# A hybrid encoder layer on eight cores: constants on other queues, the attention bias copied inside SBUF, own tokens kept on the chip

## The chip, the cores and the metric

The kernel runs on 8 cores of one Trainium2 chip. Each core works on its own 64 of the 512 tokens, without talking to the others. The metric is the device time of one execution in microseconds, that of the slowest core. Lower is better.

## What is computed

One layer (DEPTH is 1) of width 1024 on 512 tokens, all in float32. Cut to what matters here:

```python
h = rmsnorm(x, norm1_w)
gates, z, xbc, dt_raw, q, k, v, u = split(h @ w_in)
y_ssd  = ssd_mixer(z, xbc, dt_raw, ...)             # conv of 4 taps, chunked scan
y_att  = swa_sink_attention(q, k, v, sinks, rel_bias)
y_pool = pool_mixer(u, pool_w, pool_scale)          # trailing means of 2, 4, 8, 16 tokens
merged = g_ssd*(y_ssd@w_up_ssd) + g_att*(y_att@w_up_attn) + g_pool*(y_pool@w_up_pool)
x = x + merged @ w_out
h = rmsnorm(x, norm2_w)
x = x + square(relu(h @ w_mlp_in)) @ w_mlp_out
return rmsnorm(x, final_norm_w)
```

In the attention a query sees 192 keys, and its score for head h gets `rel_bias[bucket(key - query), h]`, keys before the sequence are masked, and each head has a sink in its softmax. The pooling divides by the number of tokens in the window: `(c[t] - c[t-w]) / min(t+1, w) - u[t]`.

## The kernel before, in words

**Weights.** All large weights stand in one array `wstream` of 71 loads of 1 MB (128 partitions x 8 KB), in the order of use. SyncE (SP) issues them one after the other on its DMA queue (`load_w`, L384 to L399) into a ring of 11 slots, and later six more slots. Before load n is issued SP waits until the slot that it takes is free: `FREED[n]` says by which earlier load. Load 12 waits for the slot of load 1 (`lo_ready`), load 22 for that of load 11. Loads of one queue are worked off in order. The last two loads are issued in four blocks each (L416 to L419). Ahead of all stand load 0 in two parts and `xw`, the 2 MB of the core's window of tokens (`x_raw`, L382).

**Small inputs** come on the queue of GpSimd (Pool, L429 to L452). First the unit matrix `eye`, `relb`, `onehot`, `rows`; after the last part of x seven constants (`grps`, `later`, `upto`, `tokmask`, `kmask`, `rcnt`, `poolw`). `kmask` (the mask of the keys) and `rcnt` (one over the pooling counts) are spread over 128 partitions by the host. ScalarE (ACT) issues two more, `vecs` and `wdt` (L905, L906).

**The bias** of the attention. TensorE (PE) makes the row of 256 relative distances for each of 8 heads (L559), ACT copies it to `relv_sb`, 8 partitions x 256 (L932, `rel_ready`). Pool writes each row 64 times into a scratch tensor in device memory, `rel_dram` (L439, two transfers of 256 KB), waits for both, and reads it back with a row step that is one shorter (L445, two transfers of 192 KB): so partition q of `bias` gets the row shifted by q. VectorE (DVE) adds the mask of the keys to it (L1213) and works out the scores with it (L1219) once PE has them (L621, `att_s`). Then come maximum, exponent and the normalised `probs`, which PE transposes (L630, L632).

**The end of the layer.** When PE is done with L732, Pool loads the own tokens `xtok` and the row of the final norm, spread over 64 partitions (L450, L451, 4 transfers of 128 KB). DVE adds `xtok_sb` to the product with `w_out` (L1346), PE transposes the sum for the MLP (L774). After the MLP DVE adds (L1369), multiplies with `nf_sb` (L1372), ACT and DVE scale, SP stores.

**The order of the work** on each engine is written out by hand, as PE's row of `features`, `mid` and `side` calls. `side_pair` (L479) multiplies two loads side by side for 64 tokens, `features` (L500 to L502) makes 128 features for 512 tokens in three products of split numbers, ACT and DVE split the weights (L880 `hi`, L1091 `lo`), and `down` (L832) is the second product of the MLP.

Of the kernel before, what the change touches and what calls it, by code (L numbers as in the profile page):

```python
# [19 lines left out]
F32 = mybir.dt.float32  # L20
# [46 lines left out]
N_CONST = 7  # L67
# [111 lines left out]
R_DTB, R_ALOG, R_ALL = 0, HEADS, 2 * HEADS  # L179
# [20 lines left out]
def build(nc, xw, xtok, wstream, wdt, vecs, grps, rows, nfrow, relb, onehot, poolw, eye, later, upto, tokmask, kmask, rcnt,  # L200
          out):
    rel_dram = nc.dram_tensor("rel_scratch", (AH, OWN, RELS), F32, kind="Internal").ap()

    with ExitStack() as ctx:
# [68 lines left out]
        xtok_sb, nf_sb = r.put("xtok_sb", [PANEL]), r.put("nf_sb", [PANEL])  # L273
# [15 lines left out]
        bias = put("bias", [AI, BAND])  # L289
# [4 lines left out]
        eye_sb, later_sb, upto_sb, pair_eye = put("eye_sb", [P]), put("later_sb", [P]), put("upto_sb", [OWN]), put("pair_eye", [P])  # L294
        ones, eps = put("ones", [P]), put("eps", [1])
        vec, grp, row = put("vec", [V_ALL]), put("grp", [G_ALL]), put("row", [R_ALL])
        relb_sb = put("relb_sb", [AH])
        poolw_sb, rcnt_sb = put("poolw_sb", [POOLS, P]), put("rcnt_sb", [POOLS, OWN])
        mask_sb, kmask_sb = put("mask_sb", [TOK_TILES + 1]), put("kmask_sb", [BAND])
# [18 lines left out]
        POOL_UP_BANK, MERGED_BANK, X2_BANK, HID_BANK, MLP_BANK, SUM_BANK = 5, 2, 6, 2, 4, 5  # L318
# [4 lines left out]
        def sems(*names):  # L323
# [9 lines left out]
        vec_loaded, wdt_loaded, eye_loaded, const_loaded, rel_loaded, rel_stored, bias_loaded, last_loaded = sems(  # L333
            "vec_loaded", "wdt_loaded", "eye_loaded", "const_loaded", "rel_loaded", "rel_stored", "bias_loaded", "last_loaded")
# [25 lines left out]
        hid_tp, hid_done, half_ps = sems("hid_tp", "hid_done", "half_ps")  # L360
# [18 lines left out]
        def _(sp):  # L379
# [47 lines left out]
        @block.gpsimd  # L427
        def _(pool):
            pool.dma_start(eye_sb[:], eye).then_inc(eye_loaded, 16)  # L429
            pool.dma_start(relb_sb[0:32, :], relb).then_inc(rel_loaded, 16)  # L430
            pool.dma_start(onehot_sb[0:32, :], onehot).then_inc(rel_loaded, 16)
            pool.dma_start(row[0:1, :], rows).then_inc(rel_loaded, 16)
            pool.wait_ge(x_loaded[-1], 16)
            for buffer, source in [(grp, grps), (later_sb, later), (upto_sb, upto), (mask_sb, tokmask), (kmask_sb, kmask), (rcnt_sb, rcnt), (poolw_sb, poolw)]:
                pool.dma_start(buffer[:], source).then_inc(const_loaded, 16)

            pool.wait_ge(rel_ready, 1)
            for c in range(2):
                pool.dma_start(rel_dram[:, c * OWN // 2:(c + 1) * OWN // 2], spread(relv_sb, 0, [[0, OWN // 2], [1, RELS]], 0, AH))\  # L439
                    .then_inc(rel_stored, 16)  # L440
            pool.wait_ge(rel_stored, 32)
            for g in range(AG):
                source = bass.AP(rel_dram.tensor, rel_dram.offset + AI * g * OWN * RELS + OWN - 1,
                                 [[RELS - 1, OWN], [OWN * RELS, AI], [1, BAND]])
                pool.dma_start(bias[g * OWN:(g + 1) * OWN], source).then_inc(bias_loaded, 16)  # L445

            pool.wait_ge(own_ps, 1)
            for c in range(2):
                side = slice(c * OWN, (c + 1) * OWN)
                pool.dma_start(xtok_sb[side, :], xtok[:, c * PANEL:(c + 1) * PANEL]).then_inc(last_loaded, 16)  # L450
                pool.dma_start(nf_sb[side, :], bass.AP(nfrow.tensor, nfrow.offset + c * PANEL, [[0, OWN], [1, PANEL]]))\  # L451
                    .then_inc(last_loaded, 16)  # L452

        @block.tensor
        def _(pe):
# [102 lines left out]
            pe.wait_ge(rel_loaded, 48)  # L558
            pe.matmul(ps[0:AH, REL_BANK, 0:RELS], relb_sb[0:32, :], onehot_sb[0:32, :], start=True, stop=True)  # L559
            pe.matmul(ps[:, REL_BANK, RELS:RELS + R_ALL], ones[0:1, :], row[0:1, :], start=True, stop=True).then_inc(rel_ps, 1)  # L560
# [68 lines left out]
            for i in range(AI):  # L629
                pe.transpose(ps[0:FIRST_KEYS, 7, i * P:(i + 1) * P], probs[:, i, 0:FIRST_KEYS], eye_sb[:])  # L630
            for i in range(AI):
                mm = pe.transpose(ps[:, 3, i * P:(i + 1) * P], probs[:, i, FIRST_KEYS:], eye_sb[:])  # L632
# [136 lines left out]

            def turn_x2(h):  # L770
# [20 lines left out]
            pe.wait_ge(merged_ready, 1)  # L791
            acc_wait(out0)
# [684 lines left out]
```

## Time and profile before

| | us |
|---|---|
| median of 2 runs | 265.64 (258.29 and 272.98) |
| the profiled execution | 258.99 |
| its span on the slowest core (3) | 257.1 |
| spans of the eight cores | 254.7 to 257.1 |
| TensorE clock granted (mean share) | 0.97 to 0.99 |

| | busy us | share of the span |
|---|---|---|
| PE | 228.0 | 89% |
| DVE | 102.2 | 40% |
| ACT | 74.5 | 29% |
| POOL | 10.9 | 4% |
| DMA engines (40 slices) | | 9 tenths or more in slices 2 to 37 |

The span goes from a core's first to its last instruction; the profiled execution took 1.9 us more than it. An engine that waits for nothing that the kernel needs costs nothing, so a busy share is only a first look. The chain of waits says what ended last, and the rate of the DMA engines in each stretch says what a transfer costs the others.

### The profile page before, as it was taken

The page shows a single profiled execution, that of the slowest core. Times are in us where ns is not written, and L with a number is a line of the kernel's source. Part 1 is how long each engine was busy: PE and PEld are TensorE (multiplying, and loading weights), DVE is VectorE, ACT ScalarE, POOL GpSimd, SP SyncE. Part 2 cuts the span into 40 slices and gives each one's busy share as a digit, 9 for nine tenths or more (in the row PEclk, how much of TensorE's full clock was granted, in tenths as well). Part 3 has the DMA queues.
Part 4 walks back from the last instruction along what each step waited for, and adds up shares of the span by engine and source line. Part 5 has one row for each costly group of instructions (what it writes and reads, how often), then busy time and mean ns, then how long its engine had stood idle before and what let it go on. Part 6 is the DMA issues. An engine that isn't in the chain of part 4 may idle for free.

```text
span 257.1 us, 3012 instructions; the slowest of 8 cores (254.7 to 257.1 us)
## 1 busy us (share of the span) xinstructions
PE 228.0 (89%) x1202; PEld 128.4 (50%) x1202; DVE 102.2 (40%) x179; ACT 74.5 (29%) x129; POOL 10.9 (4%) x23
## 2 busy tenths in 40 slices
PE   7999999899999999799999999999996556585790
PEld 7877687673745677357734345643331112121230
DVE  0598718799387436653454354121100100000003
ACT  2695524934177334221131640130000000000002
POOL 3014010110000000000000300000000000000000
PEclk9999999999999999999999999999999999979997
DMA  6999999999999999999999999999999999999811
GB/s 104 338 240 318 300 352 335 314 320 293 336 333 330 343 339 336 331 352 336 335 338 324 339 289 342 336 329 340 331 336 336 338 336 338 331 334 335 297 55 41
DMA packets 13854, 79.26 MB, mean 308 GB/s; under 512 B 2032, under 2 KB 2176, under 8 KB 5136
## 3 DMA queue, kind: packets, MB, share of 16 engines
q1 hardware_dynamic: 12512, 76.81, 90.2%
q0 software_dynamic: 1040, 2.14, 3.4%
q10 hardware_dynamic: 288, 0.11, 0.3%
q8 instruction: 10, 0.16, 0.3%
q14 instruction: 4, 0.03, 0.0%
HBM read 78.27 MB, written 0.79 MB: 307 GB/s over the span
## 4 chain that ended last, share of the span: by engine, by line
DMA 47%; PE 34%; DVE 8%; SPq 4%; ACT 4%; issue 1%; ACTq 0%; DVEq 0%
DMA ring<-wstream 35%; PE ps L479 17%; DMA more<-wstream 12%; PE ps L832 4%; PE ps L691 3%; DVE cacc L1103 3%; DVE w_parts L1091 2%; SPq L399 2%; SPq L382 2%; ACT w_parts L880 2%; PE ps L500 1%; PE ps L502 1%; PE ps L501 1%; PE ps L680 1%; SPq L405 1%
## 5 line engine op out<-in xcount | busy, mean ns | idle before, releaser
L500 PE MATMUL ps<-xh,w_parts 128*128 128x512 f32 x80 | 32.3, 403 | 1.0 <-DVE xl L1138 0.6
L479 PE MATMUL ps<-ring,h_t 128*64 128x512 f32 x88 | 27.0, 617 | 5.9 <-DMA ring<-wstream 3.9
L832 PE MATMUL ps<-ring,hid_t 128*64 128x512 f32 x88 | 25.7, 599 | 6.6 <-DMA ring<-wstream 5.1
L502 PE MATMUL ps<-xh,w_parts 128*128 128x512 f32 x80 | 31.3, 391 | 0.0
L501 PE MATMUL ps<-xl,w_parts 128*128 128x512 f32 x80 | 31.2, 390 | 0.0
L1091 DVE TENSOR_TENSOR w_parts<-ring,w_parts 128x1024 fp32r<-128x1024 f32 x18 | 22.0, 1224 | 18.3 <-ACT w_parts L880 18.1
L479 PE MATMUL ps<-ring,xn 128*64 128x512 f32 x120 | 29.1, 597 | 0.0
L880 ACT CAST w_parts<-ring 128x1024 fp32r<-128x1024 f32 x18 | 18.7, 1045 | 26.1 <-DMA ring<-wstream 24.5
L1103 DVE SCALAR_TENSOR_TENSOR cacc<-pre,vec,cacc 128x512 f32<-128x512 f32 x30 | 22.5, 751 | 7.2 <-ACT cacc L891 6.5
L1358 DVE TENSOR_SCALAR hid_tok<-ps 128x512 f32<-128x512 f32 x4 | 2.8, 692 | 52.4 <-PE ps L479 52.4
L1072 ACT ACTIVATE hid_t<-ps 128x512 f32<-128x512 f32 x4 | 2.4, 597 | 65.8 <-PE ps L818 65.8
L479 PE MATMUL ps<-more,h_t 128*64 128x512 f32 x40 | 16.4, 643 | 2.5 <-DMA more<-wstream 2.5
L500 PEld LDWEIGHTS ps<-xh,w_parts 128*128 128x128 f32 x80 | 15.0, 188 | 6.9 <-issue 2.5
L479 PEld LDWEIGHTS ps<-ring,h_t 128*64 128x64 f32 x88 | 8.2, 141 | 18.4 <-issue 18.4
L832 PEld LDWEIGHTS ps<-ring,hid_t 128*64 128x64 f32 x88 | 7.6, 136 | 19.5 <-issue 19.5
L832 PE MATMUL ps<-more,hid_t 128*64 128x512 f32 x40 | 14.5, 595 | 2.9 <-DMA more<-wstream 2.9
L502 PEld LDWEIGHTS ps<-xh,w_parts 128*128 128x128 f32 x80 | 15.0, 188 | 3.3
L479 PEld LDWEIGHTS ps<-ring,xn 128*64 128x64 f32 x120 | 8.6, 137 | 16.0 <-issue 15.9
L501 PEld LDWEIGHTS ps<-xl,w_parts 128*128 128x128 f32 x80 | 15.0, 188 | 2.7
L891 ACT ACTIVATE cacc<-pre,vec 128x512 f32<-128x512 f32 x10 | 8.0, 812 | 12.7 <-DVE pre L1097 12.7
L1097 DVE TENSOR_TENSOR pre<-ps,rinv 128x512 f32<-128x512 f32 x10 | 6.8, 687 | 12.1 <-PE ps L502 11.9
L896 ACT ACTIVATE conv<-cacc 128x512 f32<-128x512 f32 x10 | 6.2, 628 | 16.0 <-DVE cacc L1103 16.0
(248 smaller groups left out, 293.4 us busy)
## 6 DMA issues: line engine op xcount, KB each, us to landing
ring<-wstream SPq DMA_DIRECT2D x54, 1024.0 KB, 28.0
more<-wstream SPq DMA_DIRECT2D x14, 1024.0 KB, 24.9
ring<-wstream SPq DMA_DIRECT2D x2, 512.0 KB, 8.8
x_raw<-xw SPq DMA_DIRECT2D x4, 256.0 KB, 10.1
x_raw<-xw SPq DMA_DIRECT2D x2, 512.0 KB, 9.4
ring<-wstream SPq DMA_DIRECT2D x4, 256.0 KB, 19.1
more<-wstream SPq DMA_DIRECT2D x4, 256.0 KB, 22.2
rel_scratch<-relv_sb POOLq DMA_DIRECT2D x2, 256.0 KB, 10.0
```

The costliest lines, as they stand in the source:

```text
L479: mm = pe.matmul(ps[c * OWN:(c + 1) * OWN, bank, 0:width], x_of(k), slot(load)[:, at:at + width], start=(k == first), stop=(k == last))
L500: pe.matmul(ps[:, acc % 2, :], hi, xh[:, k, :], start=(k == 0), stop=False)
L501: pe.matmul(ps[:, acc % 2, :], hi, xl[:, k, :], start=False, stop=False)
L502: return pe.matmul(ps[:, acc % 2, :], lo, xh[:, k, :], start=False, stop=(k == KT - 1))
L691: pe.matmul(ps[:, 4 + g, :], btok[0:rows_n, n % 2, :], xwd[0:rows_n, n % 2, :], start=(c == 0), stop=(c == TOK_TILES - 1)).then_inc(state_ ...
L832: mm = pe.matmul(ps[c * OWN:(c + 1) * OWN, MLP_BANK, :], hid_t[:, n // 2 % 2, block, own_side], slot(load)[:, block * PANEL:(block + 1) * ...
L880: nc.scalar.copy(w_parts[:, unit % SPLITS, 0, :], slot(load)[:, half * D:(half + 1) * D]).then_inc(hi_ready, 1)
L891: nc.scalar.activation(cacc[:, n % 2, :], pre[:, n % 2, HALO:], ACT.Identity, bias=vec[:, V_CB + tile:V_CB + tile + 1], scale=vec[:, V_CW ...
L896: nc.scalar.activation(conv[:, n, :], cacc[:, n % 2, :], ACT.Silu).then_inc(conv_ready, 1)
L1091: dve.tensor_tensor(w_parts[:, unit % SPLITS, 1, :], slot(load)[:, half * D:(half + 1) * D], w_parts[:, unit % SPLITS, 0, :].bitcast(F32), ...
L1097: dve.tensor_tensor(pre[:, n % 2, HALO:], ps[:, acc % 2, :], rinv[:], ALU.mult).then_inc(acc_free[acc % 2], 1)
L1103: ins = dve.scalar_tensor_tensor(out=cacc[:, n % 2, :], in0=pre[:, n % 2, tap:tap + T], scalar=vec[:, V_CW + TAPS * tile + tap:V_CW + TAPS ...
```

## The change

- `rel_dram` goes. The bias is copied from `relv_sb` straight to `bias`: eight transfers on SP's queue, one a head, each 64 rows of 768 bytes, all read from the one partition of `relv_sb` that holds the head. The row for query q is read from offset q, so the queries stand in reverse order within 64.
- The order is put right by PE: `flip_sb`, a reversed unit matrix for each half, takes the place of `eye` in the transposes of q (L598) and of `probs` (L630, L632), which become plain matmuls.
- `kmask` and `rcnt` are loaded as one row each (with `rows`, into `row_in`) and spread over the partitions by PE: `kmask` with the matmul of L560, now 224 columns wide, `rcnt` with one new matmul of 256 columns into bank 3.
- `xtok` is not loaded. Pool copies the own tokens from `x_raw` to `x_own` (128 x 512), and PE adds them into the accumulation of `w_out` with eight matmuls against `eye`. DVE's addition L1346 becomes a copy. ACT (before `kvc_sb`) and DVE (before `dt_fm`) wait for Pool's copy, since they write over `x_raw`.
- The row of the final norm is loaded once (4 KB, ACT's queue) and spread by PE, two matmuls of 512 columns into bank 7; DVE's multiplication reads it there.
- Pool's queue has no transfers. `grps`, `later`, `upto`, `tokmask` and the two halves of `flip_sb` stand in SP's queue ahead of load 4; the eight of the bias ahead of load 12, behind a wait for `rel_ready`; `poolw` ahead of load 22, behind a wait for `att_max`, as it takes the place of `bias` in SBUF. `relb`, `onehot`, the three rows and `eye` stand in ACT's queue behind `vecs` and `wdt`.

```diff
-    rel_dram = nc.dram_tensor("rel_scratch", (AH, OWN, RELS), F32, kind="Internal").ap()
-        bias = put("bias", [AI, BAND])
+        bias_at = take(AI * BAND * 4)
+        bias, poolw_sb = at("bias", bias_at, [AI, BAND]), at("poolw_sb", bias_at, [POOLS, P])
...
+            def load_constants():
+                for buffer, source in [(grp, grps), (later_sb, later), (upto_sb, upto), (mask_sb, tokmask)]:
+                    sp.dma_start(buffer[:], source).then_inc(const_loaded, 16)
+                for g, first in [(0, P + 1 - (OWN - 1)), (1, P + 1 - (P - 1))]:
+                    source = bass.AP(eye.tensor, eye.offset + first, [[1, OWN], [1, P]])
+                    sp.dma_start(flip_sb[g * OWN:(g + 1) * OWN], source).then_inc(const_loaded, 16)
+            def load_bias():
+                sp.wait_ge(rel_ready, 1)
+                for h in range(AH):
+                    g, i = divmod(h, AI)
+                    source = spread(relv_sb, 0, [[1, OWN], [1, BAND]], h, 1)
+                    sp.dma_start(bias[g * OWN:(g + 1) * OWN, i, :], source).then_inc(bias_loaded, 16)
+            def load_pool_weights():
+                sp.wait_ge(att_max, 1)
+                sp.dma_start(poolw_sb[:], poolw).then_inc(pool_loaded, 16)
             for n in STREAM[1:]:
+                if n == CONSTANTS_BEFORE:
+                    load_constants()
+                elif n == BIAS_BEFORE:
+                    load_bias()
+                elif n == POOL_BEFORE:
+                    load_pool_weights()
                 load_w(n)
...
         def _(pool):
...
+            for n in range(len(X_PARTS)):
+                pool.wait_ge(x_loaded[n], 16)
+            pool.tensor_copy(x_own[:], x_raw[:, :, PRIOR:]).then_inc(x_kept, 1)
...
-            pe.matmul(ps[:, REL_BANK, RELS:RELS + R_ALL], ones[0:1, :], row[0:1, :], start=True, stop=True).then_inc(rel_ps, 1)
+            pe.matmul(ps[:, REL_BANK, RELS:RELS + R_WIDE], ones[0:1, :], row_in[0:1, 0:R_WIDE], start=True, stop=True).then_inc(rel_ps, 1)
...
+            pe.wait_ge(const_loaded, 16 * N_CONST)
             for b in range(2):
-                mm = pe.transpose(ps[:, 3, b * P:(b + 1) * P], q_sb[:, b * P:(b + 1) * P], eye_sb[:])
+                mm = pe.matmul(ps[:, 3, b * P:(b + 1) * P], q_sb[:, b * P:(b + 1) * P], flip_sb[:], start=True, stop=True)
...
+            pe.matmul(ps[:, 3, 0:POOLS * OWN], ones[0:1, :], row_in[0:1, R_WIDE:R_ALL], start=True, stop=True)
...
             pe.wait_ge(pooled, 1)
+            pe.wait_ge(pool_loaded, 16)
...
+            def own_x(h, acc):
+                for f in range(2):
+                    for c in range(2):
+                        pe.matmul(ps[c * OWN:(c + 1) * OWN, acc % 2, f * P:(f + 1) * P], x_own[:, 4 * c + 2 * h + f, :], eye_sb[:],
+                                  start=(f == 0), stop=False)
...
+            for c in range(2):
+                mm = pe.matmul(ps[c * OWN:(c + 1) * OWN, NF_BANK, :], ones[0:1, 0:OWN], nf_row[0:1, c * PANEL:(c + 1) * PANEL],
+                               start=True, stop=True)
...
-            dve.wait_ge(bias_loaded, 32)
-            dve.tensor_tensor(bias[:], bias[:], spread(kmask_sb, 0, [[0, AI], [1, BAND]]), ALU.add).then_inc(bias_ready, 1)
+            dve.wait_ge(bias_loaded, 16 * AH)
+            dve.tensor_tensor(bias[:], bias[:], spread(row, R_KEYS, [[0, AI], [1, BAND]]), ALU.add).then_inc(bias_ready, 1)
...
-                dve.tensor_tensor(x2[:, part], ps[:, acc % 2, 0:2 * P], xtok_sb[:, part], ALU.add).then_inc(acc_free[acc % 2], 1)
+                dve.tensor_copy(x2[:, part], ps[:, acc % 2, 0:2 * P]).then_inc(acc_free[acc % 2], 1)
```

Two places show how the transfers move. On SP's queue, from its start to load 24, before (`ring<-wstream` are the loads; line 399 is `load_w`):

```order
L399 DMA ring<-wstream 128x2048 x10
L399 DMA ring<-wstream 128x2048 [waits lo_ready] x3
L399 DMA ring<-wstream 128x2048 [waits light_used] x2
L399 DMA ring<-wstream 128x2048 [waits lo_ready] x2
L399 DMA ring<-wstream 128x2048 [waits light_used] x4
L399 DMA ring<-wstream 128x2048 [waits lo_ready]
```

and after (`load_w` is line 404 there):

```order
L404 DMA ring<-wstream 128x2048 x3
L422 DMA grp<-grps 128x12
L422 DMA later_sb<-later 128x128
L422 DMA upto_sb<-upto 128x64
L422 DMA mask_sb<-tokmask 128x5
L426 DMA flip_sb<-eye 64x128 x2
L404 DMA ring<-wstream 128x2048 x7
L404 DMA ring<-wstream 128x2048 [waits lo_ready]
L433 DMA bias<-relv_sb 64x1x192 [waits rel_ready]
L433 DMA bias<-relv_sb 64x1x192 x7
L404 DMA ring<-wstream 128x2048 [waits lo_ready] x2
```

The constants and the eight transfers of the bias now stand between the loads, and loads 12 and later stand behind SP's wait for `rel_ready`.

On Pool's queue the part from the constants on reads, before:

```order
L435 DMA kmask_sb<-kmask 128x192
L435 DMA rcnt_sb<-rcnt 128x256
L435 DMA poolw_sb<-poolw 128x512
L439 DMA rel_scratch<-relv_sb 8x32x256 [waits rel_ready]
L439 DMA rel_scratch<-relv_sb 8x32x256
L445 DMA bias<-rel_scratch 64x4x192 [waits rel_stored]
L445 DMA bias<-rel_scratch 64x4x192
L450 DMA xtok_sb<-xtok 64x512 [waits own_ps]
L451 DMA nf_sb<-nfrow 64x512
```

and all that Pool does behind its start-up is, after:

```order
L463 COPY x_own<-x_raw 128x512 [waits x_loaded3,x_loaded4,x_loaded2,x_loaded5,x_loaded1,x_loaded0]
```

## Rows read from the trace of the kernel before

**Rows 1.** The page: span, DMA engines and rate in 40 slices of 6.4 us.

```profile
span 257.1 us, 3012 instructions; the slowest of 8 cores (254.7 to 257.1 us)
...
DMA  6999999999999999999999999999999999999811
GB/s 104 338 240 318 300 352 335 314 320 293 336 333 330 343 339 336 331 352 336 335 338 324 339 289 342 336 329 340 331 336 336 338 336 338 331 334 335 297 55 41
```

**Rows 2.** The page: DMA queues; packets, MB, share of 16 engines' span.

```profile
q1 hardware_dynamic: 12512, 76.81, 90.2%
q0 software_dynamic: 1040, 2.14, 3.4%
q10 hardware_dynamic: 288, 0.11, 0.3%
```

**Rows 3.** The chain that ended last: start us, us, what.

```profile
66.39 30.85 DMA ring<-wstream
...
172.57 3.61 PE ps L479 x16
176.17 31.55 DMA more<-wstream
...
212.10 31.28 DMA ring<-wstream
243.52 7.11 PE ps L832 x32
```

**Rows 4.** Waits: engine line waited for: us in total, times, longest us.

```profile
SPq L399 <- PE ps L479: 78.7, 19, 12.3
...
PE ps L832 <- DMA ring<-wstream: 5.1, 3, 2.3
PE ps L479 <- DMA more<-wstream: 4.5, 2, 2.5
```

**Rows 5.** Seven stretches: us, busy (x) of each engine, clock, DMA share, GB/s.

```profile
20.00:30.00 10.00, 10.00 (x62) 6.57 (x61) 8.93 (x14) 4.66 (x8) 2.34 (x5) 1.00 1.01 315
39.00:44.00 5.00, 5.00 (x34) 3.58 (x29) 4.86 (x7) 1.82 (x2) 0.00 (x0) 1.00 1.01 334
60.00:68.00 8.00, 8.00 (x40) 4.20 (x37) 4.93 (x7) 3.03 (x6) 0.00 (x0) 1.00 1.01 295
149.00:158.00 9.00, 9.00 (x62) 4.07 (x60) 4.79 (x8) 2.99 (x5) 0.00 (x0) 1.00 0.98 289
160.00:240.00 80.00, 62.86 (x322) 24.18 (x318) 5.63 (x12) 4.77 (x9) 0.00 (x0) 0.98 1.00 336
```

**Rows 6.** Pool's queue q0 in 20:30, 39:44, 60:68, 149:158: packets, MB, share.

```profile
q0 software_dynamic: 232, 0.39, 18.8%
q0 software_dynamic: 142, 0.26, 14.2%
q0 software_dynamic: 126, 0.39, 27.6%
q0 software_dynamic: 192, 0.52, 22.7%
```

**Rows 7.** SP's queue in order of time, load 12: start us, us.

```profile
25.98 2.76 SPq L399 DMA_DIRECT2D ring<-wstream  x1
```

**Rows 8.** When the bias is wanted: ACT and DVE in order of time.

```profile
59.31 1.05 ACT L880 CAST w_parts<-ring 128x1024 fp32r<-128x1024 f32 x1 [5.52 <-DMA ring<-wstream]
...
69.06 0.96 DVE L1213 TENSOR_TENSOR bias<-bias,kmask_sb 128x768 f32<-128x768 f32 x1 [3.93 <-DMA bias<-rel_scratch]
...
72.31 0.16 DVE L1222 TENSOR_TENSOR sink_e<-nmx,nsink 128x4 f32<-128x4 f32 x1
```

**Rows 9.** Three lines: engine op xcount: duration ns min/median/max, first and last start us.

```profile
L932 ACT COPY relv_sb<-ps x1: 362/362/362, 27.1 to 27.1; 8x256 f32<-8x256 f32 x1
L621 PE MATMUL ps<-k_t,qbd x8: 326/326/430, 65.0 to 66.2; 128*128 128x192 f32 x8
L727 PE MATMUL ps<-eye_sb,conv x16: 272/272/324, 143.1 to 143.9; 128*64 128x128 f32 x16
```

More of the change, by code:

```diff
@@ L294, in build @@
         eye_sb, later_sb, upto_sb, pair_eye = put("eye_sb", [P]), put("later_sb", [P]), put("upto_sb", [OWN]), put("pair_eye", [P])
+        flip_sb = put("flip_sb", [P])
         ones, eps = put("ones", [P]), put("eps", [1])
[L296 to L299, printed above, removed]
+        vec, grp, row = put("vec", [V_ALL]), put("grp", [G_ALL]), put("row", [R_WIDE])
+        relb_sb, row_in = put("relb_sb", [AH]), put("row_in", [R_ALL])
+        x_own = put("x_own", [KT, OWN])
+        mask_sb = put("mask_sb", [TOK_TILES + 1])
         dt_sel = put("dt_sel", [HEADS])
@@ L428, in _ @@
         def _(pool):
[L429 to L452, printed above, removed]
+            for n in range(len(X_PARTS)):
+                pool.wait_ge(x_loaded[n], 16)
+            pool.tensor_copy(x_own[:], x_raw[:, :, PRIOR:]).then_inc(x_kept, 1)
         @block.tensor
@@ L629, in _ @@
             for i in range(AI):
-                pe.transpose(ps[0:FIRST_KEYS, 7, i * P:(i + 1) * P], probs[:, i, 0:FIRST_KEYS], eye_sb[:])
+                pe.matmul(ps[0:FIRST_KEYS, 7, i * P:(i + 1) * P], probs[:, i, 0:FIRST_KEYS], flip_sb[:], start=True, stop=True)
             for i in range(AI):
-                mm = pe.transpose(ps[:, 3, i * P:(i + 1) * P], probs[:, i, FIRST_KEYS:], eye_sb[:])
+                mm = pe.matmul(ps[:, 3, i * P:(i + 1) * P], probs[:, i, FIRST_KEYS:], flip_sb[:], start=True, stop=True)
             mm.then_inc(att_pt, 1)
@@ L791, in _ @@
             pe.wait_ge(merged_ready, 1)
+            pe.wait_ge(x_kept, 1)
             acc_wait(out0)
-            side_pair(upper, out0 % 2, of(merged_t), [0, 1], columns=LEFT, done=False)
-            side_pair(lower, out0 % 2, of(merged_t), [4, 5], columns=LEFT, done=False)
+            own_x(0, out0)
+            side_pair(upper, out0 % 2, of(merged_t), [0, 1], first=None, columns=LEFT, done=False)
+            side_pair(lower, out0 % 2, of(merged_t), [4, 5], first=None, columns=LEFT, done=False)
             turn_merged(1)
             acc_wait(out1)
-            side_pair(upper, out1 % 2, of(merged_t), [0, 1], columns=RIGHT, done=False)
-            side_pair(lower, out1 % 2, of(merged_t), [4, 5], columns=RIGHT, done=False)
+            own_x(1, out1)
+            side_pair(upper, out1 % 2, of(merged_t), [0, 1], first=None, columns=RIGHT, done=False)
+            side_pair(lower, out1 % 2, of(merged_t), [4, 5], first=None, columns=RIGHT, done=False)
             pe.wait_ge(merged_ready, 2)
-            side_pair(upper, out0 % 2, of(merged_t), [2, 3], columns=LEFT, done=False)
-            side_pair(lower, out0 % 2, of(merged_t), [6, 7], columns=LEFT, done=False).then_inc(half_ps, 1)
-            side_pair(upper, out1 % 2, of(merged_t), [2, 3], columns=RIGHT)
+            side_pair(upper, out0 % 2, of(merged_t), [2, 3], first=None, columns=LEFT, done=False)
+            side_pair(lower, out0 % 2, of(merged_t), [6, 7], first=None, columns=LEFT, done=False).then_inc(half_ps, 1)
+            side_pair(upper, out1 % 2, of(merged_t), [2, 3], first=None, columns=RIGHT)
             turn_x2(0)
-            side_pair(lower, out1 % 2, of(merged_t), [6, 7], columns=RIGHT)
+            side_pair(lower, out1 % 2, of(merged_t), [6, 7], first=None, columns=RIGHT)
             def up(n, part):
@@ L906, in _ @@
             act.dma_start(wdt_raw[:], wdt).then_inc(wdt_loaded, 16)
+            act.dma_start(relb_sb[0:32, :], relb).then_inc(rel_loaded, 16)
+            act.dma_start(onehot_sb[0:32, :], onehot).then_inc(rel_loaded, 16)
+            for part, source in [(slice(0, R_KEYS), rows), (slice(R_KEYS, R_WIDE), kmask[0:1]),
+                                 (slice(R_WIDE, R_ALL), rcnt[0:1].rearrange("p n t -> p (n t)"))]:
+                act.dma_start(row_in[0:1, part], source).then_inc(rel_loaded, 16)
+            act.dma_start(eye_sb[:], eye).then_inc(eye_loaded, 16)
             act.wait_ge(set_ready, 1)
@@ L932, in _ @@
             nc.scalar.copy(relv_sb[0:AH, :], ps[0:AH, REL_BANK, 0:RELS]).then_inc(rel_ready, 1)
-            nc.scalar.copy(row[:], ps[:, REL_BANK, RELS:RELS + R_ALL]).then_inc(row_ready, 1)
+            nc.scalar.copy(row[:], ps[:, REL_BANK, RELS:RELS + R_WIDE]).then_inc(row_ready, 1)
             act.wait_ge(rinv_ps, 1)
@@ L1259, in _ @@
             for n in range(POOLS):
-                own.link(dve.tensor_tensor(pool_a[:, n, PAD:], buffers[n % 2][:, n, PAD:], rcnt_sb[:, n, :], ALU.mult))
+                own.link(dve.tensor_tensor(pool_a[:, n, PAD:], buffers[n % 2][:, n, PAD:], ps[:, 3, n * OWN:(n + 1) * OWN], ALU.mult))
             dve.tensor_tensor(pool_a[:, :, PAD:], pool_a[:, :, PAD:], u_sb[:, :, PAD:], ALU.subtract).then_inc(pooled, 1)
```

28 lines of the change are left out of this document (18 added, 10 removed).

## The prediction

> **What bounds the kernel now.** I read the page's slices first. The DMA engines are busy nine tenths or more in slices 2 to 37 and move about 336 GB/s in most of them [rows 1]. 90.2% of the 16 engines' time goes to SP's queue, 3.4% to Pool's, 0.3% to ACT's [rows 2]; together that is all the time between the first and the last load. Then the chain: it ends in a load issued at 212.1 that lands 31.3 us later, 7.1 us of PE on it, and the last norm [rows 3]. The load before it in the chain also took 31.6 us from issue to landing, while 1 MB at 336 GB/s takes 3.1 us. So about ten loads stand ahead of it: SP always has a full queue, and how long an issue waits for a slot (78.7 us in total on PE) costs nothing as long as that backlog stands [rows 4]. PE looks busy in the first two thirds, but from 160 to 240 us it is busy 62.9 of 80 us [rows 5] and waits for weights [rows 4]. The bound is the DMA engines' work from end to end. Whatever takes DMA time anywhere before 243 us moves the end by as much.
>
> **What a transfer costs.** Two measures. The share of Pool's queue in its stretches [rows 6], and what the weights lose there against 336 GB/s [rows 5]. They agree: in 60:68 (the bias is read) the share is 27.6% of 8 us, 2.2 us; the rate is 295 GB/s, 2.36 MB with 0.39 MB of bias in it, so weights of 1.97 MB in place of 2.69, which is 2.1 us.
>
> **Part 1, what goes.**
> - `rel_scratch`, 0.52 MB written: 14.2% of 5 us for one of two alike, 1.4 us in all; by bytes 1.6. I take 1.5.
> - `xtok` and the spread norm row, 0.52 MB: 22.7% of 9 us is 2.0 us; by the rate (289 GB/s) weights of 2.08 MB in place of 3.02, 2.8 us. I take 2.4.
> - `kmask` and `rcnt`, 0.23 of the 0.39 MB in 20:30, which cost 18.8% of 10 us: 1.1 us.
>
> Sum 5.0 us. By bytes alone (1.28 MB at 336 GB/s) it would be 3.8, by the higher measure everywhere 5.5.
>
> **Part 2, what comes.**
> - The constants now go as rows of 20 to 512 bytes on SP's queue: 4 x 128 and 2 x 64, 640 packets. ACT's queue had 288 packets of that kind in 0.3% of 257.1 us [rows 2], 0.8 us. So 640 take 1.7 us. Before they were 0.11 of the 0.39 MB in 20:30, 0.5 us. Net +1.2; between 0 (they cost what their bytes cost) and +1.7.
> - `poolw`, `eye` and the rest only change queues: 0, give or take 0.3. `poolw` lands with load 22, near 97 us.
> - The bias: 2.2 us goes. In its place come 512 rows of 768 bytes, at the same 0.27 us a hundred 1.4 us. Net -0.8. The lower end is 393 KB at 336 GB/s, 1.2 us. The upper end is open, because no row shows sixteen engines reading one partition. The nearest from below: the write of `rel_scratch` read eight partitions, and 0.26 MB passed within 5 us [rows 6], so eight partitions give 52 GB/s at least; eight transfers at that take 7.5 us. From above: in 160:240 each engine carries 21 GB/s (336 / 16) and works a row of one partition at a time [rows 5]; if one partition gives no more to all of them, 393 KB take 18.7 us. I take 1.4, since `rel_scratch` was read beside a stream that kept 334 GB/s in all [rows 5], with no sign of a brake; the far ends stay in the range.
>
> The skill speaks against this. The Trainium skill (SBUF — State Buffer, Door 1: The DMA port swizzle) says that the rate of a transfer is set by how many of 16 ports its partitions reach, about 27 GB/s each, and four neighbouring partitions share one. By that the eight transfers, one partition each, would take 14.5 us and the kernel 267.5. The rows neither confirm nor refute it: 52 GB/s from eight partitions is just what two such ports give.
>
> **Part 3, what is hidden.** PE gets eight matmuls like L727 (16 instructions, 1.0 us [rows 9]), one of 256 and two of 512 columns with few rows, under 3 us together. After 160 us it has 17 us of idle time to hide them [rows 5]; those ahead of 176 us delay an issue of a load by a microsecond or two, against a backlog of 31 us. Without that cover they would cost 1 to 4 us. Flipping in place of transposing costs nothing: L727 is such a matmul, at 272 ns. DVE's copy for an addition, and its products from PSUM: 0. Pool's copy of x can start once x has landed, which the work ahead of the two waits for it needs as well; I count 0, and at most a microsecond.
>
> SP gains two waits, and every later load is queued behind them. `rel_ready` comes at 27.4 us [rows 9]; load 12 was issued at 26.0 [rows 7]. With eight issues of half a microsecond it goes out 5 to 6 us later. `att_max` comes at 72.5 [rows 8], load 22 was issued at 66.4 [rows 3]: up to 6 us later. At both points 9 or 10 loads are under way (load 22 took 30.9 us to land), so the engines have work; without the backlog each would cost 6 us.
>
> Who gains nothing by it: the bias waits in SP's row behind load 11, which ACT got at 59.3 [rows 8]. So it lands near 61 to 62 instead of 69, and DVE goes on with the scores at 66.4, when PE has them [rows 9], 2.7 us earlier. That is off the path of the end.
>
> **The sum.** 258.99 - 5.0 + 1.2 - 0.8 = 254.4 us, 1.8% less. The profiled execution stands near the lower of the two runs shown (258.29), and 4% from their mean of 265.64; my time is for an execution like the profiled one. A measurement tells about 2% from no change, here 5 us.
>
> **Rivals.**
> - *One partition is a bottle neck* (slower). The rows of the bias stand in the same row of work as the weights on all 16 engines. If the one partition (or what it shares with neighbours) gives 21 GB/s, the engines stand for 18.7 us in place of 1.4: 271.7 us; at 52 GB/s, 7.5 us: 260.5. I price it in between, at 266. For it: nothing on SP's queue can pass, while before the slow part was on a queue of its own. Against it: the total rate did not fall while eight partitions were read. It decides from about 10 us for the eight transfers on (then the whole is slower than before). DVE would get the bias at 72 to 78, and its wait at the mask would grow instead of going.
> - *PE is the bound after all*: its chain runs without a gap up to 176 us [rows 3], and the end depends on when slots come free. Then DMA time saved is given back in waits, and PE's additions count: 259 to 260. Against it: the backlog of 31 us.
> - *SP's waits empty the queue*: both waits, 6 us each, less the backlog. It would need the backlog to be under 6 us; 254.4 + 6 = 260 at most.
> - *The saving is larger*: 5.5 us in part 1, nothing in part 2 for the small rows: 252.7.
>
> **How the numbers follow.** Forecast as summed, 252 to 257: 0.50. One partition a bottle neck: 0.30. PE or SP's waits, 257 to 260.5: 0.12. The larger saving, 251 to 252.7: 0.08. The range leaves out the worst part of the bottle neck (above 268) and a little below: 251.5 to 268.5. The forecast's own range is 252 to 257. Faster by over 2% means under 253.8: the larger saving and about two fifths of the forecast, 0.28. Within 2% (253.8 to 264.2): the rest of the forecast, the third case and a fifth of the bottle neck, 0.48. Slower 0.24.
>
> **What would show it.** Right: bytes fall by about 1.2 MB to 78; q0 is gone; the rate is near 336 GB/s in the whole stretch from 30 to 240; DVE no longer waits for the bias; the eight transfers land within 3 us of each other; the last load lands 4 to 5 us earlier and 7.1 us of PE follow. Wrong: a slice near 60 us with a rate far below 300 and PE waiting behind it, the eight landings more than a microsecond apart (bottle neck); SP's issues with landings under 10 us (queue empty); PE without idle time after 176 (PE bound).

## The result, and the profile after

The changed kernel takes 257.55 us (median of 17 runs, 256.23 to 280.52), the kernel before 259.48 us (15 runs, 258.29 to 272.98). The ratio is 0.9913, with a 95% interval of 0.9889 to 0.9936: 0.9% faster, 2.3 us (1.7 to 2.9), so less than the 2% that the prediction names as the least that a measurement tells from no change. The forecast was 4.6 us, to 254.4 us; the profiled execution of the changed kernel took 256.83. The sign is right, the size is half.

The page of the changed kernel: its span, the DMA engines and their rate in 40 slices of 6.4 us, and the queues (packets, MB, share of 16 engines).

```profile
span 254.8 us, 3087 instructions; the slowest of 8 cores (252.2 to 254.8 us)
...
DMA  5999999989999999999999999999999999999921
GB/s 144 243 260 325 318 311 322 345 203 317 368 293 327 328 354 334 336 351 336 346 333 349 338 326 333 296 323 338 341 349 331 349 333 340 342 337 318 269 110 41
DMA packets 14582, 78.06 MB, mean 306 GB/s; under 512 B 2245, under 2 KB 3303, under 8 KB 5864
...
q1 hardware_dynamic: 14032, 77.64, 93.7%
q10 hardware_dynamic: 536, 0.22, 0.4%
```

Against [rows 1, 2]: q0 is gone and 1.2 MB with it, as forecast. But the ninth slice, 51 to 57 us, has 203 GB/s, where before it was 320, with the engines still at eight tenths. The span is 2.3 us shorter, not 4.6.

The same stretches as in [rows 5], and the one in which the new bias passes (us, busy time and count of PE, PEld, DVE, ACT and POOL, clock, DMA share, GB/s):

```profile
20.00:30.00 10.00, 9.86 (x57) 5.86 (x55) 9.50 (x15) 6.14 (x11) 0.52 (x1) 1.00 1.01 329
...
50.00:60.00 10.00, 10.00 (x52) 7.67 (x52) 9.26 (x28) 4.80 (x8) 0.00 (x0) 1.00 0.89 225
60.00:68.00 8.00, 8.00 (x41) 3.88 (x38) 5.49 (x9) 2.07 (x5) 0.00 (x0) 1.00 1.02 384
...
149.00:158.00 9.00, 9.00 (x68) 4.15 (x66) 4.93 (x9) 3.00 (x5) 0.00 (x0) 1.00 1.00 331
160.00:240.00 80.00, 69.07 (x356) 26.23 (x352) 5.63 (x12) 5.37 (x10) 0.00 (x0) 0.96 0.99 329
```

The two old holes are filled: 60:68 from 295 to 384 GB/s, 149:158 from 289 to 331. A new one stands at 50:60. A look at the DMA engines in that stretch alone (40 slices of 0.25 us) shows its floor:

```profile
DMA  9989977998897979779868859689887789969889
GB/s 360 360 262 328 295 328 301 415 409 320 286 239 202 121 177 88 104 85 115 124 97 163 120 117 213 144 247 226 190 210 126 153 185 281 271 206 313 274 251 287
```

For 3 us, from 53 to 56, the rate is 85 to 202 GB/s while the engines are busy five to nine tenths: they work on rows that deliver little. Afterwards the rate is 384 GB/s, above the usual 336, so that part of the loss is made up.

The chain that ended last (start us, us, what), PE in order of time where the last full load has landed, and DVE where the bias is used:

```profile
177.38 25.93 DMA more<-wstream
203.45 3.68 PE ps L856 x16
207.12 1.04 SPq L404
...
233.19 13.87 DMA more<-wstream
247.11 1.13 PE ps L856 x4
```

```profile
240.10 4.05 PE L856 MATMUL ps<-ring,hid_t 128*64 128x512 f32 x17 [1.33 <-DMA ring<-wstream]
```

```profile
63.86 0.95 DVE L1251 TENSOR_TENSOR bias<-bias,row 128x768 f32<-128x768 f32 x1
64.73 0.16 DVE L1252 TENSOR_SCALAR nsink<-grp 128x4 f32<-128x4 f32 x1
67.33 0.96 DVE L1257 SCALAR_TENSOR_TENSOR probs<-ps,bias 128x768 f32<-128x768 f32 x1 [2.44 <-PE ps L633]
```

The chain still ends in a load and the PE work behind it, as in [rows 3], and still waits on the DMA engines' work; 26 us from issue to landing is a backlog of eight loads. DVE adds the mask to the bias without a wait (3.93 us before, [rows 8]) and then waits for PE, as forecast.

Of the other signs that the prediction names, some came out against it. The eight transfers of the bias landed between 53.7 and 62.0 us, 8.3 us apart and not within 3; a slice near 60 us had a rate far below 300 GB/s. Both are its signs of the bottle neck, but PE did not wait behind it (busy 10.00 of 10 us in 50:60). And the end came forward less than the loads: on this core PE starts on the last full load at 240.10 us, 3.4 us earlier than before (243.52, [rows 3]), but then it waits for blocks of the last two loads and is done at 248.2, 2.4 us earlier than before (250.6).

**How the experiments are compared.** On the chips of the experiments some pairs of cores ran at a granted clock of 0.88 in most executions, of the changed kernels more often than of the one before, which lifts most medians of whole executions to 260 to 267 us; so each number below is the mean span of the cores granted 0.96 or more (the undisturbed ones), averaged over the executions with at least three of them, less the same for the kernel before on the same chip. This mean hardly depends on how many cores go into it: for the kernel before on chip 2 it is 251.0 us with eight of them, 251.3 with six and 251.3 with four. The standard error of a difference is 0.15 to 0.35 us, 0.4 for `a_no_const` and `a_const_twice`.

### The profile page after: what moved, and what is told of

Same layout as the page of the kernel before. It is cut to its first block, busy times and chain, and to the rows that moved or that the text cites. A ratio compares the mean times of both kernels' runs of the same rounds, so it can differ in the third digit from the quotient of the medians.

```text
span 254.8 us, 3087 instructions; the slowest of 8 cores (252.2 to 254.8 us)
## 1 busy us (share of the span) xinstructions
PE 233.1 (91%) x1234; PEld 130.2 (51%) x1234; DVE 102.6 (40%) x179; ACT 75.1 (29%) x129; POOL 1.4 (1%) x5
## 4 chain that ended last, share of the span: by engine, by line
PE 63%; DMA 20%; SPq 12%; DVE 2%; ACT 1%; issue 1%; DVEq 0%
PE ps L490 22%; DMA more<-wstream 16%; SPq L451 9%; PE ps L511 6%; PE ps L512 6%; PE ps L513 6%; DMA x_raw<-xw 5%; PE ps L705 3%; PE ps L856 2%; PE ps L477 2%; PE ps L478 2%; PE ps L479 2%; SPq L404 1%; PE ps L594 1%; PE ps L694 1%; SPq L410 1%
## 5 line engine op out<-in xcount | busy, mean ns | idle before, releaser
L856 PE MATMUL ps<-ring,hid_t 128*64 128x512 f32 x88 | 27.9, 639 | 7.6 <-DMA ring<-wstream 6.1
L909 ACT CAST w_parts<-ring 128x1024 fp32r<-128x1024 f32 x18 | 18.7, 1047 | 10.1 <-DMA ring<-wstream 8.5
## 6 DMA issues: line engine op xcount, KB each, us to landing
x_raw<-xw SPq DMA_DIRECT2D x4, 256.0 KB, 10.3
```

Of the source, the lines that this page charges most:

```text
L856: mm = pe.matmul(ps[c * OWN:(c + 1) * OWN, MLP_BANK, :], hid_t[:, n // 2 % 2, block, own_side], slot(load)[:, block * PANEL:(block + 1) * ...
L909: nc.scalar.copy(w_parts[:, unit % SPLITS, 0, :], slot(load)[:, half * D:(half + 1) * D]).then_inc(hi_ready, 1)
```

## The experiments

The table gives this mean span, us, and its difference to the kernel before.

| run | chip | before | this | difference |
|---|---|---|---|---|
| a_no_bias | 2 | 251.23 | 246.56 | -4.7 |
| b_no_bias | 2 | 251.23 | 247.51 | -3.7 |
| a_bias_64 | 2 | 251.23 | 247.84 | -3.4 |
| a_xtok | 2 | 251.23 | 250.78 | -0.45 |
| after_again | 14 | 251.26 | 248.67 | -2.6 |
| a_bias_alt | 14 | 251.26 | 247.41 | -3.85 |
| a_bias_pool | 14 | 251.26 | 249.16 | -2.1 |
| a_pack | 14 | 251.26 | 247.88 | -3.4 |
| a_best | 11 | 251.88 | 246.93 | -4.95 |
| a_kr | 11 | 251.88 | 250.03 | -1.85 |
| a_const_pool | 11 | 251.88 | 248.97 | -2.9 |
| a_pe | 11 | 251.88 | 249.55 | -2.3 |
| after_third | 15 | 252.26 | 249.01 | -3.25 |
| a_const_twice | 15 | 252.26 | 253.80 | +1.5 |
| a_best_again | 15 | 252.26 | 246.98 | -5.3 |
| after_fourth | 13 | 251.88 | 249.28 | -2.6 |
| a_poolw_early | 13 | 251.88 | 249.58 | -2.3 |
| a_no_const | 13 | 251.88 | 247.76 | -4.1 |

The changed kernel itself gains 2.6, 3.25 and 2.6 us on three chips, 2.8 in the mean. Where no run of it stands beside an experiment (chips 2 and 11) I compare with 2.8, and that adds some 0.3 to the error. The theory: the DMA engines' time is the bound, and every term counts in full; the gain is half because terms were sized wrongly. The rival: the saving is taken back behind the terms, by PE or in a wait.

**Yardsticks: after_again, after_third, after_fourth.** The changed kernel, unedited.

> The changed kernel as it is, to stand on the same chip beside the variants. Ratio 0.991 as before; the clean cores' spans 2.4 us under those of the kernel before.

> The changed kernel once more, as a yardstick on the same chip. The mean span of undisturbed cores is to be 2.3 to 2.6 us below that of the kernel before.

> The changed kernel once more, as the yardstick for the two runs beside it. 2.3 to 3.3 us below the kernel before in the mean span of undisturbed cores.

The gain repeats. That it differs by 0.6 us from chip to chip bounds what can be said of small terms.

**What the two kinds of bias cost: a_no_bias, b_no_bias.** The transfers of the bias go, Pool sets it to zero.

```diff
 (a_no_bias, load_bias)
-                for h in range(AH):
-                    ...
-                    sp.dma_start(bias[g * OWN:(g + 1) * OWN, i, :], source).then_inc(bias_loaded, 16)
+            pool.memset(bias[:], 0.0).then_inc(bias_loaded, 1)
 (b_no_bias, Pool)
-            pool.wait_ge(rel_ready, 1)
-            ...
-                pool.dma_start(bias[g * OWN:(g + 1) * OWN], source).then_inc(bias_loaded, 16)
+            pool.memset(bias[:], 0.0).then_inc(bias_loaded, 1)
```

> The changed kernel without the eight transfers of the bias (Pool fills the bias with zeros, so the relative bias and its order are left out; the mask of the keys stays). Forecast's price: they cost 1.4 us, so this runs 1.4 us faster than the changed kernel, about 1.4% under before (ratio 0.986). Rival, one partition brakes the row of work: they cost 3 to 5 us, ratio 0.972 to 0.980. In both the dip of the rate at 52 to 60 us goes.

> The kernel before without the write of the scratch tensor and the reading of the bias (zeros in its place). Forecast's prices: 1.5 us and 2.2 us, ratio 0.986 (3.7 us). Rival, those two were over-priced because the weights were worked off beside them: 1.5 to 2.5 us, ratio 0.990 to 0.994.

Without `rel_scratch` and the old bias, the kernel before is 3.7 us faster. The forecast's two terms for them are 1.5 and 2.2, 3.7 together; how the 3.7 measured divide between the two was not tried. Without the new bias the changed kernel gains 4.7, so the new bias costs 1.9 (4.7 - 2.8); the forecast had 1.4. Saved DMA time arrives at the end nearly in full, so the bound is what the forecast said.

**Why the new bias is dear: a_bias_64, a_bias_alt, a_bias_pool.** One reads each head's rows from 64 partitions of another tile in place of one partition (the values of the bias are left out), one changes the order of the heads, one moves the issue to Pool's queue. (`a_bias_64` also lets SP wait for `row_ready`, which the diff leaves out.)

```diff
 (a_bias_64)
-                    source = spread(relv_sb, 0, [[1, OWN], [1, BAND]], h, 1)
+                    source = row[g * OWN:(g + 1) * OWN, 0:BAND]
 (a_bias_alt)
-                for h in range(AH):
+                for h in (0, 4, 1, 5, 2, 6, 3, 7):
 (a_bias_pool: the loop stands behind the copy to x_own, after a wait for rel_ready)
-                    sp.dma_start(bias[g * OWN:(g + 1) * OWN, i, :], source).then_inc(bias_loaded, 16)
+                pool.dma_start(bias[g * OWN:(g + 1) * OWN, i, :], source).then_inc(bias_loaded, 16)
```

> The eight transfers of the bias keep their size, place and queue, but each reads 64 partitions (a row of the mask, so the relative bias is left out) in place of one. If one partition is the brake, this takes back its price: the rate at 52 to 60 us stays above 300 GB/s and the kernel is 1.5 to 3 us faster than the changed one. If SBUF to SBUF as such, or 512 short rows, are the price, it runs as the changed kernel does (ratio 0.991) and the dip stays.

> The eight transfers of the bias in the order 0, 4, 1, 5, 2, 6, 3, 7 in place of 0 to 7, so that neighbouring transfers read from different groups of four partitions. If four neighbouring partitions share one port (about 27 GB/s), two ports now work side by side as the engines are not in step: the dip at 52 to 60 us is shallower and up to 1 us comes back. If the brake is the single partition or the short rows, nothing changes (within 0.3 us).

> The eight transfers of the bias go on Pool's queue behind a wait for rel_ready, so the weights on SP's queue can pass them on each engine. If their price is that they block the row of work, it falls to what the bytes cost (1.2 us, a gain of about 1 us on the changed kernel, 0.987) and the weights' rate near their time stays above 300 GB/s. If the price is the engines' own time on short rows, it stays (0.991).

The order alone gives 1.25 us on the same chip (248.67 to 247.41), and leaves the bias at some 0.7. In whole executions its ratio to the kernel before is 0.9853 (0.9777 to 0.993). Reading from 64 partitions gives 0.6 (3.4 against 2.8), and on one chip it is 1.3 slower than no bias at all (247.84 to 246.56), near the 1.2 that the bytes cost. Its expectation of 1.5 to 3 us and a rate above 300 GB/s fell: core 6 has 306 GB/s in 48:52 and 284 in 52:56. Pool's queue gives nothing (0.5 worse), although there core 6 keeps 401 and 311 GB/s in the same stretches: the dip in the rate is not by itself the price. Here is core 6 of `after_again`, then of `a_bias_alt`, then of `a_no_bias`, the bias in 48:60 (us, busy of each engine, clock, DMA share, GB/s):

```profile
48.00:52.00 4.00, 4.00 (x22) 3.14 (x21) 2.75 (x9) 2.36 (x7) 0.00 (x0) 1.00 0.94 276
52.00:56.00 4.00, 4.00 (x19) 3.33 (x18) 3.60 (x14) 2.41 (x4) 0.00 (x0) 1.00 0.92 226
56.00:60.00 4.00, 4.00 (x25) 2.83 (x25) 3.87 (x9) 0.43 (x1) 0.00 (x0) 1.00 0.98 347
```

```profile
48.00:52.00 4.00, 4.00 (x22) 3.40 (x22) 3.51 (x12) 3.14 (x7) 0.00 (x0) 1.00 0.98 302
52.00:56.00 4.00, 4.00 (x19) 3.30 (x19) 3.64 (x15) 1.53 (x3) 0.00 (x0) 1.00 0.96 261
56.00:60.00 4.00, 4.00 (x25) 2.41 (x25) 3.93 (x6) 1.27 (x4) 0.00 (x0) 1.00 1.01 422
```

```profile
48.00:52.00 4.00, 4.00 (x22) 3.39 (x21) 3.59 (x14) 3.61 (x8) 0.00 (x0) 1.00 1.01 363
52.00:56.00 4.00, 4.00 (x19) 3.30 (x19) 3.67 (x14) 1.05 (x1) 0.00 (x0) 1.00 0.99 346
56.00:60.00 4.00, 4.00 (x26) 2.08 (x26) 3.93 (x6) 1.95 (x4) 0.00 (x0) 1.00 0.99 334
```

In 12 us `after_again` moves 3.40 MB (four times the sum of the rates), `a_bias_alt` 3.94, `a_no_bias` 4.17. The share of time stays above nine tenths in all three: what differs is how much a busy engine brings. Two things alternate with the order: the source (heads 0 to 3 lie in neighbouring partitions, 4 to 7 in the next four) and the target (heads 0 to 3 are written to partitions 0 to 63, 4 to 7 to 64 to 127). `a_bias_64` changes the source alone. The traces have the time of each of the 512 packets of 768 bytes, and it shows that the source is a cause: on chip 2 one takes 86 ns in the mean when all come from single partitions in order (`a_xtok`, whose bias is that of the changed kernel; 61 to 138 on its eight cores) and 55 ns from 64 partitions (`a_bias_64`, 53 to 59). On chip 14 it is 95 ns in order and 66 alternating. On chip 15 the order makes no difference to a packet (76 ns in `after_third`, on two cores, 77 in `a_best_again`). Whether the target has a part in the 1.25 us was not taken apart.

The Trainium skill (SBUF — State Buffer, Door 1: The DMA port swizzle) has four neighbouring partitions behind one port, and other ports for the partitions from 64 on. By this rule both alternations help, and the direction of `a_bias_alt` agrees. By its 27 GB/s an estimate for the eight transfers is 14.5 us in order and 7.3 alternating (two source ports). Measured on chip 14 are 7.7 and 5.8 us from the first landing to the last, and 1.9 and 0.7 us at the end of the kernel; the measurement decides.

**What a row of 20 to 512 bytes costs: a_no_const, a_const_twice, a_const_pool, a_pack.** The constants are left out, issued twice, issued on Pool's queue, and packed by the host into one transfer of 170.5 KB, 128 long rows.

```diff
 (a_no_const; Pool sets grp, later_sb, upto_sb, mask_sb and flip_sb to zero)
-                if n == CONSTANTS_BEFORE:
-                    load_constants()
 (a_const_twice, in load_constants, behind the six)
+                for width, source in [(G_ALL, grps), (P, later), (OWN, upto), (TOK_TILES + 1, tokmask)]:
+                    sp.dma_start(big[:, at_:at_ + width], source).then_inc(twice_loaded, 16)
+                    at_ += width
+                ...
 (a_const_pool)
-                    sp.dma_start(buffer[:], source).then_inc(const_loaded, 16)
+                pool.dma_start(buffer[:], source).then_inc(const_loaded, 16)
 (a_pack)
+                sp.dma_start(consts[:], grps).then_inc(const_loaded, 16)
```

> The changed kernel without the six small transfers of the constants ahead of load 4: Pool sets their places to zero instead (the mask, the triangles, the flips and the group matrix are left out). The forecast put their 640 short rows at 1.7 us, so the mean span of undisturbed cores would be 1.7 us below that of the changed kernel. Set against it: only their bytes, 0.5 to 0.7 us. The second set in a_const_twice cost 4.8; if the first costs as much, 4 to 5 us.

> The changed kernel in which the six small transfers of the constants (4 of 128 rows and 2 of 64 rows of 20 to 512 bytes) are issued twice on SP's queue ahead of load 4, the second time into the space of the bias, which is written only later; the bias waits for them. Nothing is left out. If 640 short rows in SP's queue cost what the forecast said, 1.7 us, or what the part of the change that is still unexplained suggests (1.2 to 1.8), the mean span of the undisturbed cores is 1.2 to 1.8 us over that of the changed kernel run beside it. If they cost only their bytes, 0.5 to 0.7. If the backlog absorbs them, nothing.

> The six small constant transfers (with the flips) go on Pool's queue once x has landed, in place of SP's queue ahead of load 4. If short rows cost more because they stand in the weights' row of work, this takes back 0.5 to 1 us (3.1 to 3.6 under before). If the rows cost the engines the same wherever they stand, it runs as the changed kernel (2.6 under before).

> The six small transfers on SP's queue (640 rows of 20 to 512 bytes) become one of 128 rows of 1364 bytes with the same content. Forecast's price of the small rows was 1.7 us against 0.5 by bytes: up to 1.0 us comes back (0.987). By the packets' own times in the trace of the changed kernel they cost under 1 us: 0.3 us or less comes back (0.990).

Without them the changed kernel is 1.5 us faster (249.28 to 247.76, with an error of 0.4); 1.7 was forecast. Packed, 0.8 (248.67 to 247.88; in whole executions the ratio to the kernel before is 0.9837, 0.9795 to 0.9879): so about half of their price was the short rows and the six issues. On Pool's queue they cost about the same, 2.9 against 2.8. Twice, they cost not 1.5 more but 4.8. SP's queue in order of time shows the second set of `a_const_twice` on core 7, and the rate of DMA in 20:32 (40 slices of 0.3 us):

```profile
11.42 0.43 SPq L423 DMA_DIRECT2D later_sb<-later  x1
11.89 0.43 SPq L423 DMA_DIRECT2D upto_sb<-upto  x1
...
14.69 3.84 SPq L431 DMA_DIRECT2D bias<-grps  x1
18.57 2.13 SPq L431 DMA_DIRECT2D bias<-later  x1
20.75 2.16 SPq L431 DMA_DIRECT2D bias<-upto  x1
...
26.09 4.73 SPq L405 DMA_DIRECT2D ring<-wstream  x8
```

```profile
GB/s 410 382 437 273 300 355 328 382 328 355 273 279 267 208 250 408 258 237 207 207 161 134 71 77 53 34 33 162 96 133 309 300 382 382 437 410 246 355 355 355
DMA packets 1865, 3.19 MB, mean 266 GB/s; under 512 B 1007, under 2 KB 1519, under 8 KB 1519
```

The first three of the first set are issued in 0.43 us each, the first three of the second set in 3.84, 2.13 and 2.16 us: SP stands in the issue, not in a wait that the program has. Load 4, issued at 15.7 in `after_third`, goes out at 26.1. At 26 to 29 us the rate falls to 33 to 162 GB/s: a run of short rows goes by with hardly a weight among them. Here SP's row of work ran low.

**The small moves and PE: a_xtok, a_kr, a_poolw_early, a_pe.** Each puts one removed piece back beside the changed kernel; `a_pe` does the eight matmuls of the own tokens (16 instructions in the trace, 1.0 us) twice, the first time into a spare bank. `a_poolw_early` also leaves out the product with `poolw`, for which the unit matrix stands in.

```diff
 (a_xtok; DVE waits for all four before it adds to out)
+                pool.dma_start(extra0[side, :], xtok[:, c * PANEL:(c + 1) * PANEL]).then_inc(extra_loaded, 16)
+                pool.dma_start(extra1[side, :], bass.AP(nfrow.tensor, ...)).then_inc(extra_loaded, 16)
 (a_kr)
+            pool.dma_start(ya_t[:, 0:3, :].rearrange("p i q -> p (i q)"), kmask).then_inc(extra_loaded, 16)
+            pool.dma_start(yp_t[:], rcnt).then_inc(extra_loaded, 16)
 (a_poolw_early, and not ahead of load 22)
+            pool.dma_start(poolw_sb[:], poolw).then_inc(pool_loaded, 16)
 (a_pe, in own_x)
+                        pe.matmul(ps[c * OWN:(c + 1) * OWN, 7, f * P:(f + 1) * P], x_own[:, 4 * c + 2 * h + f, :], eye_sb[:],
+                                  start=True, stop=True)
```

> The changed kernel plus the four transfers of 128 KB (own tokens and the spread norm row) on Pool's queue at the old place, waited for by DVE at the old place, their data unused. Forecast's price: 2.4 us, ratio 0.991 + 0.009 = 1.000. By the weights' landings, which gained 1.7 us there: ratio 0.998. If those transfers were free beside the stream: 0.991.

> The changed kernel plus the two spread loads (key mask 96 KB, pooling counts 128 KB) on Pool's queue at about the old place, waited for by DVE with the bias, their data unused. Forecast's price 1.1 us: clean cores 1.5 us under before. If it is this term that was sized wrong, 0.1 to 0.5 us: 2.1 to 2.5 under before.

> The changed kernel with the load of poolw back on Pool's queue right behind x, as before, in place of SP's queue ahead of load 22. It goes into the space of the bias, which is overwritten later, and the matmuls of the pool branch read the identity in its place: that branch's result is left out, with the same instructions. The forecast put poolw's move at nothing: then the mean span of undisturbed cores is that of the changed kernel. If the 0.26 MB were partly free at the start, because the DMA engines had time there, and are paid in full (0.8 us at 336 GB/s) in the full row of the weights, it is 0.4 to 0.9 us below. If Pool's queue makes them dearer, it is above.

> The eight matmuls that add the own tokens are issued twice (once more into an unused bank): PE has 1.0 us more work ahead of the MLP. Forecast: hidden, no change from the changed kernel (2.6 under before). Rival (PE is the bound there): 1.0 us slower, 1.6 under before.

`xtok` and the norm row cost 2.35 us (2.8 - 0.45; forecast 2.4). `kmask` and `rcnt` cost 0.95 (2.8 - 1.85; forecast 1.1). `poolw` at its old place is 0.3 slower, within the error: its move is worth nothing, as forecast, and the idea that it had been partly free at the start fell. PE's eight matmuls once more cost 0.5 (2.8 - 2.3), which lies within two errors of nothing, but also of the rival's 1.0 us: this run does not decide.

**Both gains together: a_best, a_best_again.** The alternating order and the packed constants.

> Both finds together: the bias in the order 0, 4, 1, 5, 2, 6, 3, 7, and the small constants as one transfer. If the two prices are apart (1.3 us and 0.8 us on the clean cores), the clean cores' spans are 4.6 us under before, 2.0 under the changed kernel, ratio about 0.982. If they are one and the same (less time in which SP's row of work is thin), no more than the better one alone: 3.9 under before.

> The changed kernel with the heads of the bias in alternating order (0, 4, 1, 5, 2, 6, 3, 7) and the small constants in one transfer, once more. If both gains (1.3 and 0.8 us) stand beside each other, 4.4 to 4.9 us below the kernel before in the mean span of undisturbed cores, and 2.0 to 2.4 below the changed kernel. If the two draw on the same slack, 3.5 to 4.

4.95 and 5.3 us under the kernel before on two chips, 2.0 under the changed kernel on chip 15 (249.01 to 246.98). 1.25 + 0.8 is 2.05: the two add up. In whole executions the lowest of `a_best` is 251.38, of the kernel before beside it 254.47, but the medians are 265.78 and 260.38, and the ratio of `a_best_again` is 1.0192 (1.0145 to 1.024). So the gain is shown for the mean span of the table, and not for the time of a whole execution.

## Why the prediction missed its size

**What bounds the kernel: right.** Each transfer taken out or put back moved the end by about what it takes of the DMA engines (3.7, 2.35, 0.95 us). At the end of the changed kernel PE still waits for loads, so the rival that PE is the bound fell; but its idle time in 160:240 went from 17.1 to 10.9 us. Neither of SP's two waits emptied the queue: the bias landed 24 us after its issue, and load 22, behind the second wait, 25 us after its own.

**What goes: right by the experiments.** `rel_scratch` with the old bias 3.7 forecast, 3.7 measured; `xtok` 2.4 and 2.35; `kmask` with `rcnt` 1.1 and 0.95. Together 7.2 forecast, 7.0 measured.

**The bias in its new form: mis-sized, and this is the step that failed.** It is "512 rows of 768 bytes, at the same 0.27 us a hundred 1.4 us. Net -0.8"; 1.9 were measured at the end of the kernel. In the trace of the changed kernel a packet of 768 bytes takes 91 ns, 0.57 us a hundred on 16 engines, twice the price assumed. The price per row came from transfers that read device memory, and the sentence "with no sign of a brake" was drawn from the write of `rel_scratch`, which reads eight partitions at a time. The brake exists, and the order of the heads takes 1.25 us of it off. The rival of the bottle neck was right in kind and four to ten times too large: 7.5 to 18.7 us were priced, and the engines run ahead with weights, at 384 GB/s in 60:68. It also says that the bottle neck decides from about 10 us for the eight transfers on; by its own sum that is 6 us (254.4 - 1.4 + 6 = 259).

**Where the gain arises and stops.** The semaphore of a load counts 16 landings, one of each part of it. The average landing of the 16 parts over the eight cores, in the two profiled executions, shows by how much the changed kernel is ahead, load by load. The forecast's terms, put at the loads where they fall (`poolw`, 0.8 us by bytes, leaves the start and comes back ahead of load 22), give the first column:

| stretch | what changes | forecast | traces |
|---|---|---|---|
| to load 11 | `kmask`, `rcnt`, `poolw` and the write of `rel_scratch` go, the constants come | -2.2 | -2.0 (error 0.2) |
| to loads 17 to 21 | new bias for old | -0.8 | +0.3 (0.3) |
| to loads 23 to 27 | `poolw` comes | +0.8 | +0.7 (0.1) |
| to loads 49 to 53 | `xtok` and the norm row go | -2.4 | -1.6 (0.1) |
| to loads 65 to 68 | nothing | 0 | -0.3 (0.1) |

So nearly the whole miss lies in two stretches: 1.1 us where the bias changes its form, and 0.8 us where `xtok` goes. The first stretch, which holds the constants' net of +1.2, is borne out as a sum. The last of the 16 parts tells another story: from load 44 to load 65 it lands 4.0 to 4.4 us earlier, as the forecast would have it, because the first and the last part of a load lie 6.4 us apart in place of 9.0 (load 59). Towards the end the two spreads come together (7.3 and 7.7 us, load 68), and the last block lands only 2.5 us earlier. Why the parts lie closer is not shown.

**What comes with the constants: the price is right.** 1.7 forecast, 1.5 measured for what they cost now. What they cost before, 0.5 by bytes, was never measured by itself; if it had been nearly 1.5, as `a_const_pool` could suggest, the first stretch of the table would be about 1 us further ahead than it is, with its other terms as forecast.

**What SP does: not seen, and without a price.** The forecast had the eight issues at half a microsecond and load 12 going out 5 to 6 us later. They took 0.5 to 2.9 us each, the constants delayed the loads behind them as well (load 4 from 10.3 to 14.8 us, means of eight cores), and load 12 went out 13 us later (40.1 against 26.7 us). The backlog covered it: the bias ahead of it in the queue began to land only at 52.6 us.

**PE's additions: nothing forecast, perhaps 0.5.**

**What stays open.** The experiments and the traces do not agree to the last half microsecond. By the experiments the parts make 7.0 - 1.9 - 1.0 - 0.5 = 3.6 us (1.0 is the constants' net, 1.5 - 0.5), with an error of some 0.6; the changed kernel gained 2.8 on chips 13, 14 and 15, and 2.3 in the first comparison. By the traces the sum of the stretches is 2.9 us, and the spans of the eight cores are 2.5 us shorter in the mean. The two differ in the same two terms, the bias and `xtok` (2.35 us put back on chip 2, with an error of 0.3 to 0.4, against 1.6 in the traces). Not tried: `xtok` taken out of the kernel before, the constants left out of it, and ACT's queue with the unit matrix and the row constants (536 packets in place of 288).

## What to carry to other kernels

Where the DMA engines are the bound from end to end, price each transfer by the share that it takes in its own stretch: three terms sized this way came out within 0.2 us in the experiments, though the traces put one of them, 2.4, at 1.6. Price by a row only from rows of the same kind, and a source that lies in few SBUF partitions by a run of its own; issue neighbours' rows in turn with others. Gather small constants into one transfer of long rows. To see where a change gains, compare the landings load by load, and the average part rather than the last one.

## What the hardware showed that was not expected

- Reading single SBUF partitions with 16 engines slows them by a quarter to a third for 8 us (276 and 226 GB/s in `after_again` against 363 and 346 in `a_no_bias`), and then they catch up (370 in 60:68 there, 384 in the changed kernel's profile, against 352 in `a_no_bias`). A row of 768 bytes takes 76 to 95 ns so, and 55 from 64 partitions.
- The price of short rows is not linear: 640 in front of the queue 1.5 us, 640 more behind them 4.8. An issue of SP grows from 0.43 to as much as 3.8 us while they pass.
- `rel_scratch`'s detour through device memory, 0.52 MB written and 0.39 MB read back, cost 3.7 us; the direct copy of 0.39 MB costs 1.9, or 0.7 in the better order: by bytes it would be 1.2.
- The 16 parts of one load land up to 9 us apart, and a change can move the last part by 4.2 us in the middle of the kernel and by 2.5 at its end.
